# Reordering the operand preparation of the down projection in a fused decoder kernel

**Profiler page.** One profiled execution on the slowest core, in us unless ns is written; L12 is line 12 of the kernel. 1 busy time (PEld: TensorE's weight loads), 2 busy tenths in 40 slices (PEclk: granted clock), 3 DMA queues, 4 the chain that ended last, 5 costly groups with the idle time before them and its releaser, 6 DMA issues.

```text
span 1502.7 us, 28686 instructions
## 1 busy us (share of the span) xinstructions
PE 1412.1 (94%) x11826; PEld 1242.5 (83%) x11826; DVE 1020.5 (68%) x1759; ACT 532.2 (35%) x917; POOL 602.2 (40%) x454
## 2 busy tenths in 40 slices
PE   6999999999999889898997999999999999999996
PEld 4989989999998566685777979797988989797984
DVE  6883655568852677664527895958687685958588
ACT  6342322322221567543313333332323333332324
POOL 2121221888710000002218572827456372827453
PEclk9999999999999999999999999999999999999998
DMA  7412103722206732297000322131303122131312
GB/s 210 169 42 61 29 15 62 111 67 75 63 8 216 278 120 71 101 384 258 29 3 29 114 67 104 56 114 41 108 23 128 43 87 84 56 115 43 114 32 116
DMA packets 109811, 144.59 MB, mean 96 GB/s; under 512 B 26738, under 2 KB 78774, under 8 KB 107762
## 3 DMA queue, kind: packets, MB, share of 16 engines
q1 hardware_dynamic: 107618, 138.04, 29.3%
q0 software_dynamic: 2064, 4.72, 0.8%
HBM read 126.31 MB, written 21.14 MB: 98 GB/s over the span
## 4 chain that ended last, share of the span: by engine, by line
PE 78%; DVE 11%; issue 6%; ACT 3%; POOL 1%; DMA 1%; SPq 0%; DVEq 0%; ACTq 0%; POOLq 0%
PE PS L343 7%; PE PS L344 7%; PE PS L345 7%; PE PS L2706 6%; PE PS L2708 6%; PE PS L2707 6%; PE PS L2745 5%; PE PS L2746 5%; PE PS L2747 5%; PE PS L1647 2%; PE PS L1668 2%; PE PS L1687 2%; PE PS L2199 2%; PE PS L2201 2%; PE PS L2200 2%
## 5 line engine op out<-in xcount | busy, mean ns | idle before, releaser
L2745 PE MATMUL PS<-R_wb,R_ua 128*128 128x512 f32 x448 | 178.0, 397 | 10.9 <-DVE R_ua L2951 8.8
L2973 DVE TENSOR_TENSOR R_x<-R_x,PS 128x512 f32<-128x512 f32 x256 | 161.5, 677 | 20.1 <-PE PS L2747 20.1
L2746 PE MATMUL PS<-R_wb,R_ua 128*128 128x512 f32 x448 | 174.7, 390 | 0.0
L2747 PE MATMUL PS<-R_wb,R_ua 128*128 128x512 f32 x448 | 174.6, 390 | 0.0
L2874 POOL TENSOR_TENSOR R_wb<-R_slot,R_wb 128x1024 fp32r<-128x1024 f32 x56 | 146.0, 2607 | 42.0 <-ACT R_wb L2782 42.0
L2623 DVE TENSOR_TENSOR R_wb<-R_slot,R_wb 128x1024 fp32r<-128x1024 f32 x56 | 83.2, 1486 | 98.0 <-ACT R_wb L2617 98.0
L604 POOL TENSOR_TENSOR R_w<-R_wstage,R_w 128x1024 fp32r<-128x1024 f32 x29 | 75.0, 2589 | 176.2 <-ACT R_w L599 176.2
L2782 ACT ACTIVATE R_wb<-R_slot 128x1024 fp32r<-128x1024 f32 x56 | 59.4, 1060 | 240.1 <-PE PS L2747 131.7
L343 PE MATMUL PS<-xn_high,R_w 128*128 128x352 f32 x384 | 125.9, 328 | 3.2 <-ACT R_hscr L733 2.0
L343 PE MATMUL PS<-R_w,xn_low 128*128 128x256 f32 x432 | 125.6, 291 | 0.0
L344 PE MATMUL PS<-xn_low,R_w 128*128 128x352 f32 x384 | 123.2, 321 | 2.2 <-issue 2.2
(11 more groups left out here) (441 smaller groups left out, 3848.3 us busy)
## 6 DMA issues: line engine op xcount, KB each, us to landing
R_slot<-in_w_up SPq DMA_DIRECT2D x32, 512.0 KB, 3.9
R_slot<-in_w_down SPq DMA_DIRECT2D x32, 512.0 KB, 3.3
R_t<-x_sums SPq DMA_DIRECT2D x7, 2112.0 KB, 7.7
R_wstage<-in_w_in SPq DMA_DIRECT2D x28, 512.0 KB, 4.2
R_cache<-in_cache_attn_v SPq DMA_DIRECT2D x56, 256.0 KB, 8.9
R_cache<-in_cache_attn_k SPq DMA_DIRECT2D x28, 256.0 KB, 5.8
R_cache<-in_cache_attn_k SPq DMA_DIRECT2D x7, 1024.0 KB, 9.7
bias_by_distance_copies<-bias_by_distance POOLq DMA_DIRECT2D x1, 4608.0 KB, 27.2
```

What stands on the lines that cost most here:

```text
L2745: pe.matmul(out, ul[:, f, ts], wh[:, f, :], start=(f == 0 and k in OPENS), stop=False, skip_group_check=True)
L2746: pe.matmul(out, uh[:, f, ts], wl[:, f, :], start=False, stop=False, skip_group_check=True)
L2747: mm = pe.matmul(out, uh[:, f, ts], wh[:, f, :], start=False, stop=(f == 1), skip_group_check=True)
L2973: ins = dve.tensor_tensor(part, part, PS[:, product_bank(k, p), :], ALU.add)
```

**Old kernel.**

| what | before |
|---|---|
| time, median of 3 runs | 1500.14 us |
| profiled execution: its time / its span | 1504.5 us / 1502.7 us |
| PE busy | 1412.1 us (94%) |
| DVE busy | 1020.5 us (68%) |
| POOL busy | 602.2 us (40%) |
| ACT busy | 532.2 us (35%) |
| one FFN block, 1023 to 1107 us (84.00 us): PE / DVE / POOL / ACT busy | 81.88 / 61.99 / 44.87 / 26.20 us |
| granted TensorE clock in that block | 1.00 |

**Task.**

```python
x = x + mix.astype(x.dtype) @ w_out
u = rmsnorm(x, g_ffn) @ w_up
x = x + jnp.square(jax.nn.relu(u)) @ w_down
...
y_prompt = rmsnorm(hp, g_final)
y_sample = rmsnorm(hs, g_final)
```

**Patch.** Three lists change their order; no operation is added or taken away.

- VectorE: the left low part of P2 comes after the square of the first half of u12 rather than before the sums that lead to it; the difference q21 comes ahead of the sample product's addition; the first addition of P2 comes behind the left low part of P6.
- GpSimd: the right low part of P2 comes ahead of the weight sum w11 = w22 - ta (and ahead of its wait for the sample product).
- ScalarE: for P6 the left high part comes ahead of the right one; HIGH_ORDER, from which the semaphore counts are worked out, follows.

```diff
--- before.py
+++ after.py
@@ -2541,7 +2541,8 @@
         ND, NU = 1 + 7 * 4, 7 * 4
         W_S3, W_S2, W_S4, W_S1, W_T1, W_T2, W_T3, W_T4, H_S1, H_S4 = range(10)
         HIGH_ORDER = [("up", P1), ("up", P2), ("up", P6), ("up", P7), ("up", P4), ("up", P5), ("left", P1), ("up", P3), ("right", P1),
-                      ("left", P2), ("right", P2)] + [(side, k) for k in (P6, P7, P4, P5, P3) for side in ("right", "left")]
+                      ("left", P2), ("right", P2), ("left", P6), ("right", P6)] + [
+                          (side, k) for k in (P7, P4, P5, P3) for side in ("right", "left")]
         KEPT, KEPT_AS = (P1, P6, P7), {P1: u11, P6: u12, P7: u22}
         SUMMED, SUMMED_AS = (P2, P4, P5, P3), {P2: (u11, u11), P4: (u21, u22), P5: (u22, u22), P3: (u12, u12)}
         SQUARED = ("u11", "u21", "u22", "u12 early", "u12 late")
@@ -2846,7 +2847,9 @@
                 right_high_part(b, P2)
                 if last:
                     tile_squares(NCH)
-                for k in (P6, P7, P4, P5, P3):
+                left_high_part(b, P6)
+                right_high_part(b, P6)
+                for k in (P7, P4, P5, P3):
                     right_high_part(b, k)
                     left_high_part(b, k)
                     if last and k == P5:
@@ -2905,12 +2908,12 @@
                 quarter_in(pool, b, "w12")
                 pool.tensor_tensor(ta, w12, w11, ALU.subtract).then_inc(pool_sums, 1)
                 right_low_part(b, P1)
+                right_low_part(b, P2)
                 pool.wait_ge(d_psum, ND * b + 1)
                 quarter_in(pool, b, "w22")
                 pool.wait_ge(pool_sums, sums_count(b, W_T1))
                 pool.wait_ge(right_split, 7 * b + P1 + 1)
                 pool.tensor_tensor(w11, w22, ta, ALU.subtract).then_inc(pool_sums, 1)
-                right_low_part(b, P2)
                 right_low_part(b, P6)
                 pool.tensor_tensor(w12, w22, w12, ALU.subtract).then_inc(pool_sums, 1)
                 right_low_part(b, P7)
@@ -3013,24 +3016,23 @@
                 for p in UNITS[P5]:
                     summed(b, P5, p)
                 hidden_squared(b, "u22")
-                left_low_part(b, P2)
                 summed(b, P3, 0)
                 summed(b, P3, 1)
                 hidden_squared(b, "u12 early")
+                left_low_part(b, P2)
                 summed(b, P3, 2)
                 summed(b, P3, 3)
                 hidden_squared(b, "u12 late")
+                dve.wait_ge(u_squared, squared_count(b, "u12 late"))
+                dve.tensor_tensor(q21, q11, q21, ALU.subtract).then_inc(u_added, 1)
                 dve.wait_ge(d_psum, ND * b + 1)
                 dve.tensor_tensor(x1s, x1s, PS[:, 7, 0:256], ALU.add).then_inc(d_taken, 1)
-                dve.wait_ge(u_squared, squared_count(b, "u12 late"))
-                dve.tensor_tensor(q21, q11, q21, ALU.subtract).then_inc(u_added, 1)
                 dve.wait_ge(u_added, difference_count(b, "S3"))
                 dve.tensor_tensor(s2, q22, q21, ALU.subtract).then_inc(u_added, 1)
                 for p in range(4):
                     added(b, P1, p)
-                added(b, P2, 0)
                 left_low_part(b, P6)
-                for p in range(1, 4):
+                for p in range(4):
                     added(b, P2, p)
                 added(b, P6, 0)
                 left_low_part(b, P7)
```

**Estimate beforehand.** The prediction took the GpSimd, ScalarE and VectorE chain, alternating without slack behind nearly always busy TensorE, to decide: 8 blocks x 1.8 us = 14.4 us lost. It set the point at 1512 us, range 1498 to 1518.

**After the run.** New time over old: 1.0084, so slower.

The changed kernel takes 1514.57 us (median of four runs, 1513.57 to 1515.6) against 1500.72 us before (four runs, 1499.92 to 1503.34). The ratio is 1.0084, with a 95% interval of 1.0071 to 1.0097: 13.85 us slower.

The account below looks back on a forecast made before the run.

Parts of the forecast that it names:

- the two waits: TensorE's waits per FFN block, for the third down step's left low part (8.8 us in all) and the half square (6.1 us).
- the saved time would be lost again by the fourth and fifth steps: Down stage: GpSimd, ScalarE and VectorE alternate without slack after the late weight sum, so the saved waits are lost again.
- each block would end about 1.8 us later: Each of eight FFN blocks ends about 1.8 us later, 8 x 1.8 = 14.4 us in all.
- The terms of the sum: Per block: GpSimd's low part starting 0.8 us later, and VectorE's turn of 1.0 us; the weight sum 1.8 us late.
- GpSimd's low part of the third step: It starts 0.8 us later than at 1033.53, because ScalarE makes the left high part first and the right ends near 1034.3.
- VectorE's turn ahead of the weight sum: VectorE's left low part goes ahead of GpSimd's next weight sum and costs it 1.0 us.
- The discount: In some blocks VectorE may win the first turn against GpSimd; such a block loses only some 0.4 us.
- The taking of turns: GpSimd and VectorE seem to alternate on SBUF-only operations: a 2.40 us GpSimd one takes 3.40 us behind a VectorE one.

**Why the prediction was right.**

In these parts a copy is the high part of an operand, made by ScalarE: the left copy of a hidden half, the right copy of a weight quarter. The two differences are VectorE's q21 and, from it, s2; the mark is the start of ScalarE's first right copy in a block's down stage.

**The main cause.** The change lost 13.85 us because ScalarE now makes the left copy of the third down step before the right one, while the left copy still has to wait for VectorE's second difference. That difference comes too late because GpSimd's low part of the second step, moved forward, starts 0.20 us ahead of VectorE's first difference and stretches it from 1.23 to 3.30 us. The right copy starts 1.46 us later than with ScalarE's order put back (14.83 against 13.37 us after the mark): 0.97 us for the left copy ahead of it and 0.49 us for that copy's wait. So GpSimd's low part of the third step, which needs the right copy, starts 0.65 us later than before the change, VectorE's left low part takes its turn behind it, and the weight sum w12 that comes next ends 1.62 us late. The fourth step's right copy needs that sum, and the chain makes nothing up: from there a lap of right copy, low part and next sum takes 6.97 us, where a step of TensorE takes 5.73 us. Each block grew from 84.11 to 85.69 us.

The runs show both halves of the cause. With ScalarE's order put back alone, the kernel took 1505.45 us, with GpSimd's order put back alone 1506.3 us, against 1501.78 us before: either one takes most of the loss away. With ScalarE's order as the only change it took 1527.77 us, because without VectorE's new order the second difference is late even without GpSimd's move. In that run the second difference ended 15.40 us after the mark and the sum 23.32 us; in the whole change 13.77 and 21.69 us, so the sum follows the difference one for one. With all of the change kept, and that one weight sum moved ahead of the late low part, it took 1492.22 us: the loss passes through that sum. VectorE's new order is what brings the second difference forward (11.70 us after the mark with GpSimd's order put back, against 15.40 us without VectorE's order); as the only change it was not run.

**What became of the two waits.** Before the change TensorE waited in each block for the half square (VectorE's square of half a hidden quarter, ahead of the sample product; 6.1 us in all) and for the left low part of the third step (8.8 us). The prediction held that the first wait would go, that the saved time would be lost again by the fourth and fifth steps, and that each block would end about 1.8 us later. The wait for the half square is gone, the one ahead of the third step shrank from 1.09 to 0.70 us, and that step starts 1.72 us earlier than before (19.48 against 21.20 us after the mark). New waits of 1.22 and 1.23 us stand ahead of the fourth and fifth steps, the last low part ends 1.59 us later, and the block became 1.58 us longer.

**The terms of the sum.** GpSimd's low part of the third step was expected 0.8 us late; counted from the mark it was 0.65 us late. VectorE's turn ahead of the weight sum was expected to cost 1.0 us; the sum took 3.39 us instead of 2.40. Together 1.8 us were expected and 1.62 measured.

**The discount was wrong, and the close sum is partly luck.** The terms came to 14.4 us, which from 1500.14 us gives 1514.5 us. The point was set lower, at 1512 us; the only reason given is that in some blocks VectorE might start its first difference ahead of GpSimd's moved low part. It did so in none: the first difference took 3.30 us in each of the eight blocks, where it takes 1.23 us with GpSimd's order put back. GpSimd starts the moved low part at 1026.59 and VectorE the difference at 1026.79. That 1514.5 us meets the measured 1514.57 us so closely is partly luck: the terms were 0.2 us per block too large, and the blocks account for only 12.6 of the 13.85 us.

**The taking of turns.** The prediction read it off as a guess from one 3.40 us row beside one of 2.40 us. The runs bear it out: a GpSimd operation of 2.4 us and a VectorE one of 1.2 us, both on SBUF alone, do not slow each other gradually; the later one waits for the other to end, to within 0.15 us. Where VectorE's difference came first (GpSimd's order put back) it took 1.23 us, and the GpSimd sum that started 0.59 us behind it took 2.89 us, ending 2.25 us after the difference; where GpSimd's low part came first (the whole change) the difference ended 1.09 us after it (1030.09 against 1029.00). The Trainium skill, "SBUF — State Buffer", section "SBUF: two separate sides", says that VectorE (with two inputs in SBUF) and GpSimd (reading SBUF) share a pair of ports under an exclusive lock held for the whole instruction by whichever starts first; by that rule the second has to wait in full, and these rows agree.

**What is left over.** With ScalarE's or GpSimd's order put back, the block is 0.17 and 0.21 us longer than before, 1.4 and 1.7 us in eight blocks, while the ratio of the times is 0.23% and 0.26% above 1, 3.5 and 3.9 us. Most of the rest stands in the last block: in these two traces, and in that of ScalarE's order alone, GpSimd's last low part there starts 3.1 us after the operation before it ends; in the traces before and after it is 1.5 us, some 1.6 us less. It waits for ScalarE's right copy, which waits for TensorE. Why TensorE comes later there was not found.

**What to carry to other kernels.**

Where several engines hand pieces of one operand to each other, the wait that TensorE shows need not be the place to look for slack: follow the list of the helper on which the chain turns, and ask what stands behind the piece that is moved. On an engine that works through its list in order, a copy whose input comes late holds up the copy behind it: here that order of two copies, as the only change, cost 26 us where the input came late; where VectorE made the input early, the kernel with that order stayed within 0.3% of the one before. An operation that needs nothing new belongs into the idle time of its engine, ahead of one that waits: here one such sum, moved, was worth about 22 us.

**What was not expected of the hardware.**

Squares on VectorE also take their turn with GpSimd: one over 528 elements per partition, whose two tensor inputs are the same tile in SBUF, took 0.71 us where GpSimd was idle when it started and 1.18 us where GpSimd's low part was running; over both places in a block its mean rose from 709 to 945 ns with the change. VectorE's additions from PSUM did not change: 677 ns before, 675 ns after, in all 256 of them.
